# Casting feed-forward weights with GpSimd's DRAM-to-DRAM transfers in a two-layer hybrid trunk

## The edit

The 34 slabs of layer 0's feed-forward 2 (22 of gate/up, 12 of down) and the 24 down slabs of layer 1 no longer pass through staging tiles and ScalarE. GpSimd issues DMAs from the float32 weights in DRAM to the bf16 copies in DRAM, and the DMA converts the type. A gate/up slab takes three such DMAs, a down slab two or one: 88 for layer 0, issued from unit 46 on in steps of 4/5 of a unit, and 44 for layer 1. All layer 0 feed-forward 2 slabs then come into the ring by plain loads, in pass 0 too. Because these slabs are not multiplied by the norm's vector any more, VectorE multiplies the rows by it (G2, in the former staging tile 3) where it scales them ahead of feed-forward 2 in layer 0; that instruction has two tensor operands in place of one. The background casts that remain use one staging tile (2) for their result in place of two.

```diff
@@ -187,18 +188,19 @@
     _cv.append((u, 0, slab_key(r), "in", r))
 for e, nm in enumerate(MKEYS[:7]):
     _cv.append((24 + 5 * e, 1, (nm, 0, 0), "mx", e))
-N_EARLY = 8
 _b = 0
-for key in [(nm, 0, 0) for nm in MKEYS[7:]] + [("gu2", 0, s) for s in range(N_EARLY)]:
+for key in [(nm, 0, 0) for nm in MKEYS[7:]]:
     _cv.append((UN[2, 0] + 3 + (5 * _b) // 2, 2, key, "bg", _b))
     _b += 1
-for r in range(2 * NU + N_EARLY, 3 * NU):
-    _cv.append((slab_end(r - NRING) + 1, 0, slab_key(r), "in", r))
 _u = UN[4, 0] + 3
+LATE_AT = {}
 for nm, cnt in (("gu1", 22), ("dn1", 12), ("mix", 11), ("gu2", 22), ("dn2", 12)):
     for s in range(cnt):
-        _cv.append((_u, 2, (MKEYS[s], 1, 0) if nm == "mix" else (nm, 1, s), "bg", _b))
-        _b += 1
+        if nm in ("dn1", "dn2"):
+            LATE_AT[nm, 1, s] = _u
+        else:
+            _cv.append((_u, 2, (MKEYS[s], 1, 0) if nm == "mix" else (nm, 1, s), "bg", _b))
+            _b += 1
         _u += 5
 _cv.sort(key=lambda c: c[0])
 CV = [(u, key, kind, dst) for u, _, key, kind, dst in _cv]
@@ -223,6 +225,16 @@
     HELD.append(_held.get(PIECES[i]))
     _held[PIECES[i]] = i
 
+GU_PARTS = ((0, 3), (3, 6), (6, 8))
+DIRECT = [("gu2", 0, _s) for _s in range(NJ)] + [("dn2", 0, _s) for _s in range(12)] + list(LATE_AT)
+DIRECT_PARTS = {key: 3 if key[0] == "gu2" else 1 if key[2] % 6 == 5 else 2 for key in DIRECT}
+DIRECT_SUM = {}
+for _e, _key in enumerate(DIRECT):
+    DIRECT_SUM[_key] = DIRECT_PARTS[_key] + (DIRECT_SUM[DIRECT[_e - 6]] if _e >= 6 else 0)
+DIRECT_AT = table()
+for _i, (_key, _h) in enumerate((key, h) for key in DIRECT for h in range(DIRECT_PARTS[key])):
+    DIRECT_AT[LATE_AT[_key] + 2 * _h if _key in LATE_AT else 46 + (4 * _i) // 5].append((_key, _h))
+
 NEXT_OF = {}
 for i, (u, key, kind, dst) in enumerate(CV):
     if kind != "bg":
@@ -281,6 +292,8 @@
     xs_d = nc.dram_tensor("xs", [SEQ, D], F32, kind="Internal").ap()
     scr = {c[1]: nc.dram_tensor(f"scr_{c[1][0]}_{c[1][1]}_{c[1][2]}", [128, 2048], BF16, kind="Internal").ap()
            for c in CV}
+    for c in DIRECT:
+        scr[c] = nc.dram_tensor(f"scr_{c[0]}_{c[1]}_{c[2]}", [128, 2048], BF16, kind="Internal").ap()
 
     with ExitStack() as es:
         def sb(name, shape, dt):
@@ -386,10 +400,13 @@
                 return FW[dst % NRING][:]
             if kind == "mx":
                 return MW[dst % 3][:]
-            return ST[2 + dst % 2][:].bitcast(BF16)
+            return ST[2][:].bitcast(BF16)
 
         def cv_width(i):
-            nm, l, s = CV[i][1]
+            return key_width(CV[i][1])
+
+        def key_width(key):
+            nm, l, s = key
             return 1024 if nm in ("dn1", "dn2") and s % 6 == 5 else 2048
 
 
@@ -772,8 +791,8 @@
                     wait_slab_free(act, dst - NRING)
                 if kind == "mx" and dst >= 3:
                     wait_stored(act, CV_OF[MKEYS[dst - 3], 0, 0])
-                if kind == "bg" and i > 1 and CV[i - 2][2] == "bg":
-                    wait_stored(act, i - 2)
+                if kind == "bg" and CV[i - 1][2] == "bg":
+                    wait_stored(act, i - 1)
                 o = cv_dest(i)
                 for h in range(2):
                     sl, c = ST_COUNT[i, h]
@@ -1018,7 +1037,12 @@
                 elif i >= NPE + 2:
                     dve.wait_ge(s.tr[i % 2], 16 * ((i - NPE) // 2))
                 dve.wait_ge(s.prs, i + 1)
-                dve.tensor_scalar(XB[i % 2][:], xrow(p, t), sm(8 + i % 8), None, ALU.mult).then_inc(s.pxb, 1)
+                if stage == 3 and p < 8:
+                    dve.wait_ge(s.g2, 16)
+                    dve.scalar_tensor_tensor(XB[i % 2][:], xrow(p, t), sm(8 + i % 8), G2[:], ALU.mult,
+                                             ALU.mult).then_inc(s.pxb, 1)
+                else:
+                    dve.tensor_scalar(XB[i % 2][:], xrow(p, t), sm(8 + i % 8), None, ALU.mult).then_inc(s.pxb, 1)
 
             def row_copy(p, t):
                 i = PN[p, 1, t]
@@ -1331,6 +1355,23 @@
                     pool.wait_ge(s.osq, 8 * k + 2 * t + 2)
                     root(sm(48 + t), sm(40 + t), sm(44 + t), EPS).then_inc(s.ors, 1)
 
+            def cast_in_dram(key, h):
+                nm, l, x = key
+                e = DIRECT.index(key)
+                if h == 0 and e >= 6:
+                    pool.wait_ge(s.direct[e % 6], 16 * DIRECT_SUM[DIRECT[e - 6]])
+                if nm == "gu2":
+                    k0, k1 = GU_PARTS[h]
+                    c0 = (x % 2) * DFF + (x // 2) * 256
+                    src = dr["ffn2_w_gu"][l].rearrange("(k p) c -> p k c", p=128)[:, k0:k1, c0:c0 + 256]
+                    out = scr[key][:, k0 * 256:k1 * 256].rearrange("p (k c) -> p k c", c=256)
+                else:
+                    hh, q = divmod(x, 6)
+                    src = dr["ffn1_w_down" if nm == "dn1" else "ffn2_w_down"][l].rearrange("(j p) c -> p j c", p=128)[
+                        :, 4 * q + 2 * h:4 * q + 2 * h + 2, hh * 512:hh * 512 + 512]
+                    out = scr[key][:, h * 1024:(h + 1) * 1024].rearrange("p (j c) -> p j c", c=512)
+                pool.dma_start(out, src).then_inc(s.direct[e % 6], 16)
+
             pool.memset(NH[:], -0.5)
             pool.memset(X[2][:, 0, :], 0.0).then_inc(s.prp, 1)
             pool.memset(IDF, 0.0).then_inc(s.prp, 1)
@@ -1351,6 +1392,8 @@
                         root(sm(32 + (f % 2) * 4 + t), dn_ss(f, 0, t), dn_ss(f, 1, t), 16.0 * EPS).then_inc(s.frs, 1)
                 for k, sl in MIX_AT[n]:
                     mixer(k, sl)
+                for key, h in DIRECT_AT[n]:
+                    cast_in_dram(key, h)
                 for it in PSQ_AT[n]:
                     i = PN[it]
                     pool.wait_ge(s.psq, i + 1)
@@ -1469,8 +1512,11 @@
                     wait_slab_free(sp, r - NRING)
                 if key not in loaded:
                     loaded[key] = r
-                    wait_stored(sp, CV_OF[key])
-                n = cv_width(CV_OF[key])
+                    if key in DIRECT_PARTS:
+                        sp.wait_ge(s.direct[DIRECT.index(key) % 6], 16 * DIRECT_SUM[key])
+                    else:
+                        wait_stored(sp, CV_OF[key])
+                n = key_width(key)
                 sp.dma_start(FW[r % NRING][:, 0:n], scr[key][:, 0:n]).then_inc(s.fw[r % NRING], 16)
 
             def load_mw(k, i):
@@ -1553,6 +1600,9 @@
                     sp.wait_ge(s.prv, 2)
                 for p, t in x_at.get(n, ()):
                     load_x(p, t)
+                if n == UN[2, 4]:
+                    sp.wait_ge(s.cast, last_in + 1)
+                    vec(G2, "ffn2_pre_g", 0, s.g2)
                 if n in gf_at:
                     m = gf_at[n]
                     sp.wait_ge(s.dml, DN[JOBS[m - 1][-1], 1, 3] + 1)
```

More of the change, by code:

```diff
@@ L113 @@
 LAST_SLOT = 62
+PLACE = {0: [3 + (s * 29) // 62 for s in range(63)], 1: [2 + (s * 30) // 62 for s in range(63)],
+         15: [5 + (s * 27) // 62 for s in range(63)]}
+BASE = {0: UN[2, 0], 1: UN[3, 0], 15: UN[LANE[14, 2], 0]}
 def MU(k, s):
[L117 to L122, removed]
+    if k in PLACE:
+        return BASE[k] + PLACE[k][s]
     return UN[LANE[k - 1, 2], 0] + 5 + s
@@ L258 @@
         FWL_AT[slab_end(r - NRING) + 1].append(r)
+TAPN = {k: {s: 4 if s in (3, 4) else 2 if s in (5, 9) else 3 for s in range(3, 24)} for k in range(NP)}
 TAPS = {}
[L261 to L267, removed]
+for _k in range(NP):
+    _i = 0
+    for _s, _n in sorted(TAPN[_k].items()):
+        TAPS[_k, _s] = [divmod(i, 2)[::-1] for i in range(_i, min(62, _i + _n))]
+        _i += _n
 NTAP = sum(len(v) for v in TAPS.values())
@@ L275, in build @@
 def build():
-    assert NTAP == 62, NTAP
+    assert NTAP == 62 * NP, NTAP
     nc = bass.Bass("TRN2", target_bir_lowering=False, dynamic_dma_scratch_size=512)
@@ L333, in build @@
         PROW = X[2][0:NROW, 1, 0:256].rearrange("p (l c) -> p l c", l=2)
+        G2 = ST[3]
         XNS = XNT[2][:].rearrange("p a b -> p (a b)").bitcast(F32).rearrange("p (a b) -> p a b", a=2)
@@ L438, in build @@
         s.ybt, s.gf, s.gmx = sem("ybt"), sem("gf_ld"), sem("gm_ld")
+        s.direct = [sem(f"direct{i}") for i in range(6)]
+        s.g2 = sem("g2_ld")
         s.pg, s.par, s.wg = sem("pg_ld"), sem("par_ld"), sem("wg_ld")
@@ L1037, in taps @@
                 l = k // 8
-                for cc, i in TAPS[sl]:
+                for cc, i in TAPS[k, sl]:
                     n = 62 * k + 2 * i + cc
@@ L1151, in mixer @@
                     dve.tensor_tensor(GATE, GATE, TI, ALU.mult).then_inc(s.yy, 1)
-                if sl in TAPS:
+                if (k, sl) in TAPS:
                     taps(k, sl)
@@ L1524, in sync_program @@
                     x_at.setdefault(u + 2 * t, []).append((p, t))
+            last_in = max(i for i, c in enumerate(CV) if c[2] != "bg")
             gf_at = {UN[JOBS[m][0], 2]: m for m in range(1, len(JOBS))}
```

## The computation

```python
def rms_norm(x, g):
    y = xf * lax.rsqrt(jnp.mean(xf * xf, axis=-1, keepdims=True) + NORM_EPS)
    return y * g

def swiglu(x, w_gu, w_down):
    g, u = jnp.split(x @ w_gu, 2, axis=-1)
    return (jax.nn.silu(g) * u) @ w_down

for l in range(2):
    x = x + 0.5 * rms_norm(swiglu(rms_norm(x, ffn1_pre_g[l]), ffn1_w_gu[l], ffn1_w_down[l]), ffn1_post_g[l])
    proj = rms_norm(x, mix_pre_g[l]) @ w_in[l]
    # y_a: gated linear recurrence; y_b: sliding-window attention; y_c: 31-tap convolution
    ...
    y = jnp.concatenate([rms_norm(y_a, gg[:256]), rms_norm(y_b, gg[256:768]), rms_norm(y_c, gg[768:])], axis=-1)
    x = x + rms_norm(y @ w_out[l], mix_post_g[l])
    x = x + 0.5 * rms_norm(swiglu(rms_norm(x, ffn2_pre_g[l]), ffn2_w_gu[l], ffn2_w_down[l]), ffn2_post_g[l])
```

## The kernel as it stood

| | before |
|---|---|
| times of 3 runs | 5119.11, 4794.38, 5088.82 us |
| median | 5088.82 us |
| the profiled execution: time, span | 4799.06 us, 4797.5 us |
| spans of the 8 cores in it | 4771.2 to 4797.5 us |
| mean granted TensorE clock of the cores | 0.980 to 0.983 |
| TensorE matmul busy | 4509.4 us (94%) |
| VectorE busy | 3053.0 us (64%) |
| ScalarE busy | 2025.2 us (42%) |
| GpSimd busy | 502.2 us (10%) |
| DMA, all queues | 986.86 MB, mean 206 GB/s |

### Profiler output for the unedited kernel

The page is one execution under the profiler, slowest core; times in us unless marked ns, Lnnn a source line. Parts: engine busy times, 40 slices in busy tenths (PEclk is TensorE's granted clock), DMA queues, the critical chain, the costliest instruction groups (busy, mean ns, idle before and its releaser), DMA issues.

```text
span 4797.5 us, 75538 instructions; the slowest of 8 cores (4771.2 to 4797.5 us)
## 1 busy us (share of the span) xinstructions
PE 4509.4 (94%) x21968; PEld 2058.0 (43%) x22408; DVE 3053.0 (64%) x5089; ACT 2025.2 (42%) x4273; POOL 502.2 (10%) x989
## 2 busy tenths in 40 slices
PE   7987868999999999999999999999999999999889
PEld 3433323444444444444444444444444444444434
DVE  3257654757667476675757667585766758576763
ACT  5645564544444454544433333333333333333341
POOL 0010101110011110011010011111001110100110
PEclk8998989999999999999999999999999999999999
DMA  8976767877978878898865556556556665655534
GB/s 257 283 213 206 212 207 231 252 233 235 265 225 262 237 228 259 246 274 233 253 197 166 177 179 192 172 178 171 166 174 183 193 167 180 170 164 165 160 105 155
DMA packets 586144, 986.86 MB, mean 206 GB/s; under 512 B 259752, under 2 KB 368528, under 8 KB 585744
## 3 DMA queue, kind: packets, MB, share of 16 engines
q1 hardware_dynamic: 585744, 982.01, 68.9%
HBM read 810.94 MB, written 114.29 MB: 193 GB/s over the span
## 4 chain that ended last, share of the span: by engine, by line
PE 69%; DVE 9%; issue 8%; DMA 6%; ACT 5%; SPq 2%; POOL 1%; DVEq 0%; ACTq 0%; POOLq 0%
PE ps L497 20%; PE ps L509 19%; PE ps L540 8%; PE ps L567 7%; PE ps L706 4%; PE ps L552 4%; PE ps L527 3%; DVE mf L1047 2%; DMA st<-ffn_w_down 2%; DMA xnt<-xb 2%; DMA st<-w_in 1%; DVE t L987 1%; DMA st<-ffn_w_gu 1%; DVE x L1010 1%; ACT st L800 1%
## 5 line engine op out<-in xcount | busy, mean ns | idle before, releaser
L497 PE MATMUL ps<-xnt,fw 128*128 128x512 bf16 x5472 | 1344.4, 386 | 128.4 <-DVE t L987 92.1
L509 PE MATMUL ps<-xnt,fw 128*128 128x512 bf16 x5524 | 1331.3, 381 | 5.8 <-issue 0.2
L497 PEld LDWEIGHTS ps<-xnt,fw 128*128 128x128 bf16 x5632 | 542.8, 99 | 786.2 <-issue 188.5
L987 DVE SCALAR_TENSOR_TENSOR t<-t,ps 128x512 f32<-128x512 f32 x704 | 481.2, 684 | 618.8 <-ACT t L760 618.2
L760 ACT ACTIVATE t<-ps 128x512 f32<-128x512 f32 x704 | 416.6, 595 | 1030.9 <-PE ps L497 991.0
L509 PEld LDWEIGHTS ps<-xnt,fw 128*128 128x128 bf16 x5632 | 554.4, 98 | 676.4 <-issue 21.1
L540 PE MATMUL ps<-fw,ht 128*128 128x512 bf16 x2918 | 657.7, 382 | 6.5 <-DVE t L987 3.2
L1047 DVE SCALAR_TENSOR_TENSOR mf<-cin,par,mf 128x512 f32<-128x512 bf16 x960 | 661.4, 744 | 0.0
L993 DVE TENSOR_TENSOR ht<-t,ps 128x512 bf16<-128x512 f32 x682 | 468.8, 687 | 151.0 <-PE ps L509 106.8
L540 PEld LDWEIGHTS ps<-fw,ht 128*128 128x128 bf16 x2976 | 291.9, 98 | 365.9 <-issue 29.0
L1285 POOL TENSOR_SCALAR sm<-sm 128x1 f32<-128x1 f32 x256 | 72.7, 284 | 3097.1 <-ACT xnt L830 1770.9
(11 more groups left out here) (161 smaller groups left out, 3780.7 us busy)
## 6 DMA issues: line engine op xcount, KB each, us to landing
fw<-scr_gu SPq DMA_DIRECT2D x646, 512.0 KB, 5.5
fw<-scr_dn SPq DMA_DIRECT2D x290, 512.0 KB, 4.3
st<-ffn_w_gu SPq DMA_DIRECT2D x160, 512.0 KB, 8.2
st<-ffn_w_down SPq DMA_DIRECT2D x76, 512.0 KB, 8.1
scr_gu<-st SPq DMA_DIRECT2D x52, 512.0 KB, 6.3
mw<-scr_w SPq DMA_DIRECT2D x48, 512.0 KB, 3.9
scr_gu<-fw SPq DMA_DIRECT2D x36, 512.0 KB, 7.3
x<-x SPq DMA_DIRECT2D x32, 512.0 KB, 10.0
```

Of the source, the lines that this page charges most:

```text
L497: ins = pe.matmul(bank(bg), w[:, kc * 256 + (j % 2) * 128:kc * 256 + (j % 2) * 128 + 128], xnt[:, kc, :], start=kc == 0, stop=kc == 7)
L509: ins = pe.matmul(bank(bg + 1), w[:, kc * 256 + (j % 2) * 128:kc * 256 + (j % 2) * 128 + 128], xnt[:, kc, :], start=kc == 0, stop=kc == 7)
L987: dve.scalar_tensor_tensor(tt, tt, 1.0, bank(fbank(f) + 2 * (j % 2)), ALU.add, ALU.mult).then_inc(s.q, 1)
```

## Measured

The edit cost 1.0% of the run time.

The changed kernel is about 1% slower: the ratio of its times to those of the kernel before is 1.0105, with a 95% interval of 1.0086 to 1.0124. The medians of 15 runs each are 4852.82 and 4794.66 us, so about 50 us were lost where I had forecast 45 us of gain. In many executions the cores of one die were granted a lower clock and took longer, so the ratio leaves these out, and each total in the experiments is the slowest core of a die whose four cores all kept 0.969 or more, as a median over such dies: 4789.6 us for the kernel before and 4841.7 for the changed one.

A forecast was written before the change was run, and what follows sets the result against it. TensorE was taken to bound the kernel after about 757 us, so the change could act mainly in the third job. The sum was 4797 - 49 - 8 + 5 + 5 = 4750 us, with a range of 4690 to 4840.

The forecast's parts named there:

- The third job becomes 49 us shorter: Third job, 519 to 757 us: without casts in ScalarE's queue it falls from 238 us to the second job's 189.
- The second job gains 8 us, for 32 us fewer casts: Second job, 189 us: losing 8 background casts frees 32 us of ScalarE, counted as 8 us since ScalarE alone doesn't bind.
- 5 us for the rows' multiplication: VectorE's row scaling in layer 0: second tensor operand, 1.37 us instead of 0.749, at most 20 us; 5 us lost.
- 5 us of lost time for the 88 transfers, since DMA shares of 0.64 and 0.68 have room: Layer 0's casting transfers: they fall in stretches where DMA has room, so 5 us are lost.
- Layer 1 gains nothing: After about 757 us, where TensorE bounds the kernel: taking layer 1's down casts off ScalarE gains nothing.
- The strongest other side: First three jobs: slow GpSimd transfers or roots blocked behind them lose some 100 us net, 4900 us; slower by over 2%: 0.10.

## Review

### Why the prediction was wrong

The forecast was 4750 us (4690 to 4840), a gain of 45 us; the ratio measured is 1.0105, a loss of about 50.

**The main cause.** The casting transfers stand in GpSimd's queue ahead of small results that VectorE, ScalarE and TensorE need, and each transfer starts only when the one before it has landed (0.3 us after the landing in 112 of 131 pairs on core 0, never before it). At the end of the first job (between the 44th and the 45th of VectorE's gate products) ScalarE's sums of squares were ready at 293 us, and the root for the residual came at 323 us, after six transfers; TensorE waited 26.9 us in one piece. The end of the first job took 129.2 us in place of 90.1 and the second job 259.3 in place of 222.5 (means over four cores). With everything but the transfers moved from GpSimd to VectorE, the change costs -0.8 us and 13.2 us in those places, so some 64 of the 76 us that those two places lost are this queue. The whole kernel then took 4882.2 us against 4886.7 for the kernel before with the same edit, where the change as it was made costs 52 us (4841.7 against 4789.6). Both kernels of that pair used reciprocals in place of the norms' roots, and the kernel before became some 97 us slower by the edit, most of it after the third job; the stretches above lie ahead of that.

**"The third job becomes 49 us shorter": right in its mechanism, a fifth too large.** It took 213.5 us in place of 252.0 (38.5 less; on the core that the forecast was read from, 43). The size was in part luck: the forecast took the length of the second job for the new one, by windows that are not cut at the jobs' marks; cut at them the second and the third job were 222.5 and 252.0 us before, only 29.5 apart, and the third fell below the second. The casts of 26 slabs are gone from ScalarE, and the wait of TensorE for the gate product fell from 22.9 to 6.5 us in 140 us of that job.

**"The second job gains 8 us, for 32 us fewer casts": wrong in sign.** ScalarE did get the time (90.55 us busy in place of 115.01), but no gain from it shows. The job grew by 36.8 us. About 24 of them are GpSimd's queue, since with everything but the transfers off GpSimd the growth was 13.2. Most of the other 13 can be read from the trace: the background casts now share one result tile, so ScalarE stands 10.0 us before a cast until the store of the one before has landed, a mixer's tile comes late behind it, and TensorE waits 12.2 us. The waits of the changed kernel, 300 to 420 us:

```profile
ACT st L807 <- DMA scr_w<-st: 10.0, 1, 10.0
```

With GpSimd freed, the same wait was 12.1 us and TensorE's wait for that tile 14.3, where its control has 2.1, which is about the 13 us; the kernel before has no such wait of ScalarE. No run gave the second tile back by itself, so this part is read from the trace and not isolated.

**"5 us for the rows' multiplication": about right.** The instruction took 1.28 us (1.37 forecast from twice the 512 columns), and the kernel without it was 3 to 9 us shorter.

**"5 us of lost time for the 88 transfers, since DMA shares of 0.64 and 0.68 have room": the step that failed.** The transfers were priced as traffic alone, in the second and third job. Two things were left out of the sum, and in place of its 5 us they cost about 64 in GpSimd's queue and 5 more in the first job. First, GpSimd is the engine that issues them, and a transfer's cost to that queue is idle time ahead of the next one, 2.7 us at best and mostly more (3.5 us or more from start to start on core 0), where the page's busy time shows 0.7. Second, GpSimd goes through its program as fast as its waits let it: the first 12 transfers, written for units 46 to 54, went out from 41 to 146 us, in the first job, where the DMA share was 0.97 (40 to 160 us; 0.85 without them). Then the queue stood for 118 us before a wait for rows, and the next transfers piled up at the roots of the first job's end. The first job became 5.4 us longer, and 5.8 with GpSimd freed, which I put down to the early ones; no run left them out alone. The DMA lists of 40 to 160 us, the kernel before and the changed one (KB each, median us to landing), show it in the weights' loads, which land after 13.2 us in place of 8.8:

```profile
st<-ffn_w_gu SPq DMA_DIRECT2D x20, 512.0 KB, 8.8
```

```profile
q0 software_dynamic: 4288, 2.10, 15.8%
...
st<-ffn_w_gu SPq DMA_DIRECT2D x20, 512.0 KB, 13.2
```

**"Layer 1 gains nothing": right, and it lost a little.** From the fourth job on, the changed kernel took 7.3 us more (3969.6 against 3962.3); with the rows not multiplied by the norm's vector 3.3 more; with the norms' roots on VectorE in both kernels 12.4 more (4065.5 against 4053.1). Whether the 44 late transfers do it wasn't tried.

**The strongest other side** that the forecast named was this one, a queue blocked with the roots behind it, priced at some 100 us of net loss and given a tenth. Its mechanism was the real one and its price twice too high: the first three jobs lost 43 us net. The changed program shows the roots between units 54 and 72 among some 20 transfers; that a transfer takes 4 us or more there is known only from the trace of the changed kernel.

The Trainium skill's page "DMA: Bandwidth & Descriptors", section "SWDGE vs HWDGE vs iDMA", says that a DMA issued from GpSimd has its descriptors computed by cores of GpSimd itself, while one issued from the SyncE or ScalarE queue has them made by dedicated hardware, and that a cast within a DMA can only be issued from GpSimd. The trace agrees so far as a casting transfer is busy on GpSimd for a median of 0.75 us (0.71 to 1.19) and the issue of a slab load takes 0.32 us on SyncE's queue. The loss here isn't this busy time, though, which is 4.5 us for the six transfers ahead of the late root; it is the wait for each landing.

### What to carry to other kernels

A casting transfer in GpSimd's queue is to be priced by the time from its start to the start of the next transfer (3.4 to 16 us here), not by its busy time (0.7 us). Take that from a trace, multiply by the number of transfers between two results that others wait for, and compare with the slack of those results. Compare the start of each DMA with the landing of the one before it: if it never comes earlier, they go one at a time, and full DMA engines slow that queue down too. An engine at 10% busy can still be on the critical path if the few things it makes are waited for.

Where bulk issues and small urgent results share a queue, either move the urgent ones to the engine that uses them or put the bulk behind them; and look where the queue really runs, since a program without waits runs ahead of the schedule that it was written for (12 transfers written for units 46 to 54 of the first job had gone out by 146 us).

An experiment that frees a queue has to free all of it. With only the norms' roots moved to VectorE, the wait appeared at the next product of GpSimd (47.6 us), and the total alone would have spoken for the wrong theory.

### What the runs showed of the hardware

GpSimd's casting transfers from DRAM to DRAM (128 x 2 or 3 rows of 256 elements for gate/up, 128 x 2 rows of 512 for down) went one at a time: each started 0.3 us or more after the one before had landed, in all 5240 pairs that follow each other in the traces of the five kernels that have them. On SyncE's queue 1652 of 1932 DMAs started before the one ahead had landed. From one start to the next it was 3.4 us at the least, a median of 4.1 at 265 to 350 us of the changed kernel (landings after a median of 3.8), and a median of 9.9 before 160 us, where the DMA share was 0.97 (landings after a median of 9.9) and the loads beside them took 13.2 us. An instruction that computes could start on GpSimd 0.75 us after a transfer. Whether a larger descriptor scratch than this kernel's (dynamic_dma_scratch_size=512) would let several be under way wasn't tried.

These transfers are also dear in DMA time. The queues of the changed kernel's whole span (packets, MB, share of 16 engines' time):

```profile
q1 hardware_dynamic: 540000, 909.12, 62.5%
q0 software_dynamic: 41536, 28.84, 4.8%
```

That is 2.4 times the DMA time for a megabyte counted (4.8% x 4844.6 us / 28.84 MB = 8.1 us against 62.5% x 4844.6 us / 909.12 MB = 3.3 us). The 28.84 MB are what the 58 slabs take in bf16 (52 of 0.524 MB and 6 of 0.262), so the page counts what a casting transfer writes; its source, in float32, is twice that size. Part of the 2.4 may be this; the parts were not separated.
